# A hybrid decoder layer on one core: output projection by operand rows for six of eight sets, token tiles for the last two

### Which function is being tuned?

```python
n = rms_norm(h, norm_mix_w)
y_conv, y_ssd = conv_heads(n @ w_in), ssd_heads(n @ w_in)      # each 1024 wide
h = h + concat(y_conv, y_ssd) @ w_out                          # 2048 x 1024
n = rms_norm(h, norm_ffn_w)
top_vals, top_idx = lax.top_k(n @ router_w + router_b, 4)      # of 32 experts
gates = softmax(top_vals)
for each expert e, over the rows routed to it:
    gu = xb @ w_gate_up[e] + b_gate_up[e]                      # 1024 x 2048
    act = glu * sigmoid(1.702 * glu) * (lin + 1)               # both clipped at 7
    y += (act @ w_down[e] + b_down[e]) * gate                  # 1024 x 1024
out = rms_norm(h + y, norm_final_w)
```

### What does the change do?

Five parts.

1. Sets 4 and 5 join the sets that run set by set. Sets 6 and 7 alone run tile by tile, and the tail of tile `m-1` stands between the halves of tile `m`'s sets (`halves`). Nothing is picked inside the tiles.
2. SP loads expert 0's pieces earlier, by the new order of `wout_used`: 2 and 6 at 5; 3, 7 and 10 at 6; 4 and 8 at 7; 5, 9 and 11 at 8. The loads of `x` for tiles 2 and 3 follow `h2_ready`.
3. The first two experts' rows are picked turned: `pick(m)` has 128 columns of `h2` as the stationary operand and the 192 chosen slots of both experts moving, for eight column blocks, four tiles: 32 products of 192 columns in banks 0 to 3. There is no copy and no `turn_picked`. To have the columns of `h2` in the order in which the experts want them, the host permutes the columns of `w_out`, of `x` and the rows of `router_w` (`by_block`). DVE instructions that read `h2` beside rows in natural order are cut into four of 256 columns each (`scaled`, `rows`).
4. `gate_up(FIRST)` now uses banks 5 to 7 and `gate_up(SECOND)` banks 0 to 2, behind `gu_free`.
5. On DVE `scaled(2)` and `scaled(3)` come after the first expert's rows. The exponentials of the gates and `gated` are done once for all tiles, after them. ACT takes all exponentials last.

```diff
@@ SP
-            for m in range(TT):
-                if m == TT - 1:
-                    for n in range(4):
-                        sp.wait_ge(wout_used, 5 + n)
-                        for q in (2 + n, SLOTS + n):
-                            sp.dma_start(slot(q), one_piece(0, q)).then_inc(w_in[q], 16)
...
-                sp.wait_ge(n2_ready, m + 1)
-                sp.dma_start(n2_d[m * P:(m + 1) * P, :], n2b[:, m % 2, :]).then_inc(n2_out[m % 2], 16)
+            for used, free_slots in ((5, (2, 6)), (6, (3, 7, 10))):
+                sp.wait_ge(wout_used, used)
+                for q in free_slots:
+                    sp.dma_start(slot(q), one_piece(0, q)).then_inc(w_in[q], 16)
+            for m in range(2):
+                sp.wait_ge(h2_ready, m + 1)
+                sp.dma_start(x_res[:, m, :], xrow_d[(m + 2) * P:(m + 3) * P, :]).then_inc(x_res_in[m], 16)
...
+            normed(0)
+            normed(1)
+            for used, free_slots in ((7, (4, 8)), (8, (5, 9, 11))):
...
+            normed(2)
+            normed(3)
@@ ACT
+            for m in range(TT):
+                square(m)
+                turned_rows(m)
+                part_sums(m)
+                root(m)
@@ DVE
-                v.scalar_tensor_tensor(n2b[:, m % 2, :], h2[:, m, :], small[:, m:m + 1], w_ffn, ALU.mult, ALU.mult
-                                       ).then_inc(n2_ready, 1)
+                for l in range(LANES):
+                    ins = v.scalar_tensor_tensor(lane_of(n2b[:, m % 2, :], l), h2_lane(m, l), small[:, m:m + 1], lane_of(w_ffn, l),
...
+            for m in range(1, TT):
                 residual(m)
+                choose(m - 1)
+                mean(m)
+                place(m - 1)
+                over_root(m)
+                if m == 1:
+                    scaled(1)
             choose(3)
             place(3)
-            scaled(3)
...
             turned_in(x0T, 0)
...
+            scaled(2)
+            scaled(3)
+            gated()
...
-            activations(0, 0, False)
+            activations(0, 0, False, at=5)
...
-            activations(1, 1, at=5)
+            activations(1, 1)
...
             def rows(m):
                 dve.wait_ge(yk_in[1][m], 16)
...
+                for l in range(LANES):
+                    steps.done(v.scalar_tensor_tensor(lane_of(o_sb[m], l), lane_of(yk(m, 1)[:, 0, :], l), gate[2], h2_lane(m, l),
                                                       ALU.mult, ALU.add))
@@ PE
-            for r in range(2, 4):
+            for r in range(2, 6):
                 for m in range(TT):
                     ins = out_proj(r, m)
                 ins.then_inc(wout_used, 1)
...
+            def pick(m, b0=0, b1=KC):
+                pe.wait_ge(chosen_ready, max(4, 2 * m + 2))
+                for b in range(b0, b1):
+                    ins = mm(turned[:, b, 0:2 * BLOCK], token_columns(m, b), chosen[:, m, :, :].rearrange("p e s -> p (e s)"),
+                             start=m == 0 and b % 2 == 0, stop=m == TT - 1, skip_group_check=True)
+                    if m == TT - 1 and b % 4 == 3:
+                        ins.then_inc(first_done, 1)
...
             for m in range(1, TT):
+                out_proj(6, m, (0,))
+                n2_transposes(m - 1)
+                ins = out_proj(6, m, (1,))
+                if m == TT - 1:
+                    ins.then_inc(wout_used, 1)
+                logit_parts(m - 1)
                 if m > 1:
                     rank(m - 2)
+                out_proj(7, m, (0,))
+                logits(m - 1)
+                out_proj(7, m, (1,)).then_inc(wout_used if m == TT - 1 else out_done, 1)
...
-            gate_up(FIRST, x=x0T, between=lambda: turn_picked(2))
+            pe.wait_ge(xT_half, 1)
+            gate_up(FIRST, x=x0T, at=5, between=lambda: pe.wait_ge(xT_half, 2))
...
-            gate_up(SECOND, at=5)
+            gate_up(SECOND)
```

More of the change, by code:

```diff
@@ L875, in _, with square @@
                 y_high(2 * r + 1)
-            def root(m, between=None):
+            def square(m):
                 act.wait_ge(h2_ready, m + 1)
                 a.activation(junk, h2[:, m, :], ACT.Square, accum_out=small[:, m:m + 1]).then_inc(h2_ss, 1)
[L880 to L883, removed]
             def turned_rows(m):
@@ L887, in turned_rows, with part_sums @@
                 act.wait_ge(lanes_done, m)
[L888 to L894, removed]
+                a.copy(n2T.rearrange("p c t -> p (c t)"),
+                       bank[:, 2 * m:2 * m + 2, :].rearrange("p a b -> p (a b)")).then_inc(n2T_ready, 1)
+            def part_sums(m):
                 act.wait_ge(lanes_done, m + 1)
@@ L897, in route, with root @@
                 a.copy(lane_sums, bank[:, 2 * m, 0:P]).then_inc(part_ready, 1)
-                act.wait_ge(top_ready, m + 1)
[L899 to L913, removed]
+            def root(m):
+                act.wait_ge(rs_raw, GROUPS + 1 + m)
+                a.activation(small[:, m:m + 1], small[:, m:m + 1], ACT.Sqrt).then_inc(rs_root, 1)
+            for m in range(TT):
[3 more added lines that the diff above has]
+                root(m)
+            for m in range(TT):
+                act.wait_ge(top_ready, m + 1)
+                a.activation(gates[:, m * TOPK:(m + 1) * TOPK], top[:, m * 8:m * 8 + TOPK], ACT.Exp, bias=soft[:, m:m + 1],
+                             accum_out=soft[:, TT + m:TT + m + 1]).then_inc(gate_e, 1)
             act.wait_ge(gmT_done, 1)
@@ L1705, in _, with out_proj @@
             pe.wait_ge(yc_ready, 2 * TT + 2)
-            def out_proj(r, m):
+            def out_proj(r, m, halves=(0, 1)):
                 pe.wait_ge(out_lo_ready, r + 1)
                 pe.wait_ge(y_lo_ready, 2 * r + 2)
-                for e in range(2):
+                for e in halves:
                     t = 2 * r + e
@@ L1827, in _ @@
             logits(3)
-            pick_first(2, 0)
-            pick_first(2, 1)
+            pick(1, 2)
+            pick(2, 0, 2)
             rank(3)
-            pick_second(2, 0)
-            pick_first(3, 0)
-            pick_first(3, 1).then_inc(first_done, 1)
+            pick(2, 2)
             counts()
-            pick_second(2, 1)
-            turn_picked(1)
+            pick(3)
             def lanes(first_bank, width, x, at, w, first, last):
@@ L1868, in gate_up @@
                     lanes(at, 2 * FF_LANE, x, q, extra[q] if apart else slot(q), q == 0, q == GU - 1).then_inc(gu_used, 1)
-                    if between is not None and q == 4:
+                    if between is not None and q == 3:
                         between()
```

173 lines of the change are left out of this document (64 added, 109 removed).

### What did one profiled run look like?

The page is one execution under the profiler, slowest core; times in us unless marked ns, Lnnn a source line. Parts: engine busy times, 40 slices in busy tenths (PEclk is TensorE's granted clock), DMA queues, the critical chain, the costliest instruction groups (busy, mean ns, idle before and its releaser), DMA issues.

```text
span 1496.9 us, 37253 instructions
## 1 busy us (share of the span) xinstructions
PE 1474.9 (99%) x15435; PEld 799.8 (53%) x15435; DVE 618.4 (41%) x1269; ACT 255.5 (17%) x348; POOL 331.6 (22%) x518
## 2 busy tenths in 40 slices
PE   9999999999999999999999999999999999999997
PEld 7998998977873333344334433344333443334443
DVE  6767988868445411232112321122211322112326
ACT  4533433356231000000000000000000000000002
POOL 1000000000022242223222332223322233222330
PEclk9999999999999999999999999999999999999999
DMA  4642232331438999999999999999999999999977
GB/s 143 252 156 85 113 113 112 134 119 59 166 108 326 387 421 422 424 420 418 420 423 419 418 418 419 422 420 422 417 419 420 418 415 421 416 421 419 416 311 284
DMA packets 53991, 484.27 MB, mean 324 GB/s; under 512 B 14590, under 2 KB 15234, under 8 KB 21570
## 3 DMA queue, kind: packets, MB, share of 16 engines
q1 hardware_dynamic: 38690, 459.13, 74.7%
q0 software_dynamic: 15264, 24.63, 4.4%
HBM read 467.54 MB, written 25.00 MB: 329 GB/s over the span
## 4 chain that ended last, share of the span: by engine, by line
PE 74%; DMA 19%; DVE 4%; issue 1%; ACT 1%; POOL 0%; SPq 0%; DVEq 0%; POOLq 0%; ACTq 0%
PE bank L1844 47%; DMA ring<-in_moe 16%; PE bank L1525 15%; PE bank L1716 6%; DMA n_scratch<-reg_b 1%; DVE w_lo L978 1%; DMA ring<-in_w_in 1%; PE bank L1544 1%; PE bank L1653 1%; PE bank L1656 1%; PE bank L1668 0%; PE bank L1922 0%; PE bank L1654 0%; PE bank L1683 0%; DVE reg_tq L1068 0%
## 5 line engine op out<-in xcount | busy, mean ns | idle before, releaser
L1844 PE MATMUL bank<-ring,moe_f 128*32 128x512 f32 (+1 forms) x12216 | 986.5, 485 | 5.3 <-DMA ring<-in_moe 4.0
L1844 PEld LDWEIGHTS bank<-ring,moe_f 128*32 128x32 f32 x12216 | 395.4, 110 | 595.4 <-issue 434.4
L1421 DVE STREAM_TRANSPOSE moe_f<-bank 128x768 f32<-128x768 f32 x32 | 31.5, 983 | 618.9 <-PE bank L1844 611.9
L1525 PE MATMUL bank<-n_hi,w_hi 128*128 128x258 f32 (+2 forms) x608 | 190.6, 313 | 2.7 <-DVE w_lo L978 2.7
L1525 PE MATMUL bank<-n_lo,w_hi 128*128 128x258 f32 (+2 forms) x608 | 186.3, 306 | 0.0
L1525 PE MATMUL bank<-n_hi,w_lo 128*128 128x258 f32 (+2 forms) x608 | 186.3, 306 | 0.0
L637 POOL DMA_INDIRECT moe_f<-n_scratch,idx_next x96 | 100.8, 1050 | 263.4 <-DVE moe_f L1403 238.5
L922 ACT ACTIVATE moe_f<-moe_f 128x768 f32<-128x768 f32 x32 | 27.0, 844 | 719.6 <-DVE moe_f L1425 719.6
L1525 PEld LDWEIGHTS bank<-n_hi,w_hi 128*128 128x128 f32 x608 | 114.4, 188 | 10.7 <-issue 3.0
L1525 PEld LDWEIGHTS bank<-n_lo,w_hi 128*128 128x128 f32 x608 | 114.5, 188 | 6.8 <-issue 1.7
L1525 PEld LDWEIGHTS bank<-n_hi,w_lo 128*128 128x128 f32 x608 | 114.5, 188 | 5.5
(11 more groups left out here) (293 smaller groups left out, 1055.8 us busy)
## 6 DMA issues: line engine op xcount, KB each, us to landing
ring<-in_moe SPq DMA_DIRECT2D x184, 2048.0 KB, 21.8
ring<-in_w_in SPq DMA_DIRECT2D x24, 1024.0 KB, 5.7
ring<-in_moe SPq DMA_DIRECT2D x13, 1024.0 KB, 12.1
expert_rows<-reg_k POOLq DMA_DIRECT2D x8, 1024.0 KB, 6.4
ring<-in_w_out SPq DMA_DIRECT2D x8, 1024.0 KB, 4.9
ring<-expert_rows SPq DMA_DIRECT2D x8, 1024.0 KB, 12.1
ring<-acs_scratch SPq DMA_DIRECT2D x4, 1024.0 KB, 6.9
idx_raw<-slot_table POOLq DMA_DIRECT2D x140, 0.8 KB
```

The costliest lines, as they stand in the source:

```text
L1421: v.transpose(glu.rearrange("p b (g r) -> p g b r", g=GRANULES), gate).then_inc(gate_raw, 1)
L1525: ins = mm(out, w[:, n % 2, c * P:(c + 1) * P], x[:, c, first:first + width], start=c == 0 and m == 0, stop=c == KC - 1 and m == 2)
L1844: ins = mm(out[l * LANE:(l + 1) * LANE, g * width:(g + 1) * width], x[:, at, g * LANE:(g + 1) * LANE], w[:, l * width:(l + 1) * width], st ...
```

### How long did it take before?

| | |
|---|---|
| median of 3 runs | 1499.95 us (1499.34 to 1501.9) |
| the profiled execution's own time | 1498.53 us |
| its span, first to last instruction | 1496.9 us |
| PE busy | 1474.9 us, 99% of the span |
| DVE, ACT, POOL busy | 618.4, 255.5, 331.6 us |
| granted clock of PE | 0.999 |
| HBM read | 467.54 MB |

### Faster or slower?

The kernel now needs 0.7% less time.

The changed kernel takes 1489.53 us (median of 8 runs, 1488.39 to 1490.14), the kernel before 1499.71 on the same chip: ratio 0.993, 95% interval 0.9919 to 0.9941, or 10.2 us faster (8.8 to 12.1). The forecast was 1491.0, 9.0 faster.

The account below looks back on a forecast made before the run. Bound: PE's start of the experts and the weight backlog behind it, from a late restart of loads. 4.5 + 0.8 - 1.5 + 2.2 + 3.8 - 0.8 = 9.0 us faster, 1491.0 us; range 1489 to 1493.5.

Parts of the forecast that it names:

- Two regimes: Expert loop: PE sets the pace until pairs take 25 us to land, then weights do; avoiding this second regime saves 3.8 us.
- Start of the landing times: Weight pairs in the expert loop: landing in 7 to 9 us at 510 to 560, 21 to 23 at the end.
- Expert 0's start: End of projection and tail: projection ends at 446.6, tail takes 13.4, expert 0 starts at 460.1 us, 4.5 earlier.
- The picks: Tail after the projection: 32 products of 192 columns at 0.33 us each, 10.6 us in all, loads hidden.
- The rival's 6.8 us of loads: Picks in the tail: 107 ns show per weight load, start 6.8 us later, 1498; its rival (picks cost more) had 0.12.
- What was costed at next to nothing: Projection tiles: stalls between h2 and its transposes, with half a set in place of one, cost 0.1 us in all.
- the 3.8 us: Projection: it ends 3.8 us earlier because four pick_first leave the tiles.
- Between experts 0 and 1: PE's list there: turn_picked gone, 0.8 us won; the second gate-up's wait for gu_free, 1.5 us lost.
- From there to the loop: Before the second expert's loop: PE's wait of 2.19 us for weights is gone, 2.2 won.
- The restart: SP's queue: stores take 3 to 4 us in place of 19; piece 3 of expert 1 goes out about 475, 12.5 earlier.
- The end: Last part on DVE: splitting 1024-column instructions into four costs 0.42 us each, 0.8 lost for tiles 2 and 3.
- PE's start: PE reaches its expert loop 4.5 + 0.8 - 1.5 + 2.2 = 6.0 us earlier.

Follow-up runs that it names:

- third: The changed kernel with piece 3 of the second expert, and all pairs behind it, held until gu_used 8 in place of 4: 1492.12 us.
- fourth: The changed kernel with pieces 2, 6, 3, 7 and 10 of expert 0 issued only at wout_used 7, with 4 and 8: 1501.05 us.
- eighth experiment: Kernel before with sets 4, 5 set by set, earlier loads, old picks; residual(m + 1) ahead of place(m), turned rows copied before the wait for the mean: 1496.49 us.
- fifth: The changed kernel without the second expert's wait for gu_free, run a second time: 1488.52 us.
- second: The changed kernel without the wait for gu_free, and piece 3 of the second expert issued ahead of SP's wait for the block list: 1488.3 us.
- seventh experiment: The changed kernel without the wait for gu_free, with scaled(2) and scaled(3) moved into DVE's idle times, ahead of the first expert's rows: 1489.0 us.
- sixth experiment: The kernel before with sets 4 and 5 set by set, the tail between half sets and the earlier loads; old picks and engine lists kept: 1501.94 us.
- first experiment: The changed kernel without the second expert's wait for gu_free: 1487.66 us.

### Why was the prediction right, point by point?

- **Two regimes.** Right. Landing grows by 0.5 us an expert in every run in which it could be read, and the weight loads enter the chain at 1249.93 when the restart is put off (third) and at 1133.77 when the loads are late (fourth). The loop is 923.0 to 924.0 us wherever the restart is 36.7 us or more ahead of it, and 925.5 to 927.5 at 33. Forecast 3.8, measured 4.0 in the changed kernel and 3.1 in the eighth experiment. "Ahead" is counted from a loop start that the waits in between move as well. Counted from the second expert's first product, the restart is 0.5 us late in the kernel before and 0.9 late in the fourth (loops of 927.1 and 927.5 us), 2.1 early in the third (925.5), 5.6 in the fifth (923.8) and 8.2 in the changed kernel (923.1); at 10.0 to 10.7 the loop gets no shorter (923.0 to 924.0).
- **Start of the landing times: mis-sized.** Forecast 7 to 9 us at the start and 21 to 23 at the end, measured 11.8 and 24.4. The working took each microsecond of an earlier restart as one less of backlog. That fails below some 11 us: with 36.7 to 41.7 us ahead the landing stays at 11.1 to 12.6. Pairs that wait for their slots are shown for the changed kernel at 476 to 480 us only, and for the lower rate behind 492 us no cause is shown. The second regime never came in the changed kernel, as forecast, but with 0.6 us to spare, not 2 to 4; in experiments 2, 5, 7 and 8 it came for the last one or two experts.
- **Expert 0's start.** Forecast 4.5 earlier, measured 3.15, or 3.75 without the offset of 0.6. The projection ends at 447.7 (forecast 446.6, so 0.5 late without the offset), since small waits for `h2` cost more than the 0.1 allowed: 1.6 us in four waits ahead of the transposes, one of them behind the projection. The prediction's reason for 0.1, that before nothing stalled there, is a misreading: the kernel before has three such waits, 1.1 us. The tail took 13.7 (forecast 13.4).
- **The picks.** Forecast 0.33 us a product of 192 columns, measured 2.68 to 2.70 for eight, 0.335. The rival's 6.8 us of loads, an estimate, are not seen: each of these products has new weights and the same 128 rows. The Trainium skill ("TensorE: Matmul & The Clock Gate", Part 3, The mechanism) says that a load overlaps running products only when the row groups differ; the same section also lets a load go ahead when it is for the background weight buffer, which the prediction left out.
- **What was costed at next to nothing.** The price of the tail with half a set in front of it was put at 0.1 us, with DVE's and ScalarE's work in the gap. That holds only for the new lists of these two engines; with the old ones it is 4.8 us of waits (sixth experiment), and expert 0 starts 5.9 us later than with the two lists mended (473.00 against 467.10, eighth). The prediction named neither reordering as something on which the 3.8 us rested.
- **Between experts 0 and 1.** `turn_picked` gone, as forecast. The wait for `gu_free` idles PE for 1.68 us. The second expert's products start 2.2 us after the first's last, against 0.5 before: 1.75 lost, forecast 1.5. The first experiment won 1.85 back. From there to the loop 2.6 us were won, forecast 2.2.
- **The restart.** Forecast 475, measured 476.29, or 475.7 without the offset. The stores took 4.4 to 5.1 us in place of the 3 to 4 assumed and of 19.02, the block list 6.0.
- **The end: wrong sign.** Forecast 0.8 lost, measured 0.8 won. The split instruction costs what was said (L1490 x4, 1.67 us, against 1.28). What the sum lacked is the scatter of an expert's rows ahead of it, whose duration is 1.6 us shorter, first before, then after:

```profile
1459.08 4.17 DMA expert_rows<-moe_f,idx_now
```

```profile
1450.16 2.53 DMA expert_rows<-moe_f,idx_now
```

The gather behind it is the same (5.05 and 5.06). This scatter takes 3.8 to 4.2 us in the three kernels with the old picks (before, 6, 8) and 2.4 to 3.0 in the seven others; why is not shown. The other differences in the table's column "rest" come from two more things. In the sixth and the eighth PE's first products there run at the lower clock, 1.7 us more. In the second and the seventh DVE waits longer for gathered rows: 12.53 and 21.42 us of that gather stand in their chains, against some 5 in the others.

So PE's start gave 4.9 us at the loop in place of 6.0, the loop 4.0 in place of 3.8, and the rest 0.8 in place of -0.8: two errors of opposite sign left 9.7 against 9.0, and that part of the hit is luck.

### What carries over to other kernels?

In a loop where transfers are a little slower than the engine they feed, look at how long the same transfer takes from issue to landing early and late: the growth per turn and the level at which the engine waits tell how much an earlier start of the queue can be worth. They do not tell from where on it is worth nothing; here that was some 11 us of landing time, and only runs showed it. A store that gates the next loads should be issued when the queue ahead of it is empty; making its data sooner was no help otherwise (seventh experiment). When less work stands between a result and its reader, check the list of the engine that makes the result: the slack that hid its order may be what was removed.

### What did the runs show of the hardware?

A store of 512 KB, issued behind ten weight pieces, took 19.02 us; with most of the pieces landed it took 4.4 to 5.1 (changed kernel). Idle time of PE can cost more than its length. Windows of the fourth experiment behind the idle of 6.03 us, then of the sixth behind that of 2.02 us (the clock is the third number from the right):

```profile
489.00:492.00 3.00, 2.44 (x12) 0.68 (x16) 0.78 (x1) 0.00 (x0) 0.30 (x2) 0.50 0.46 33
492.00:495.00 3.00, 3.00 (x24) 0.94 (x20) 0.00 (x0) 0.00 (x0) 2.39 (x3) 0.63 0.65 246
```

```profile
436.00:438.00 2.00, 1.34 (x9) 1.35 (x9) 0.75 (x2) 1.35 (x3) 1.36 (x2) 0.76 0.35 51
438.00:440.00 2.00, 2.00 (x7) 1.62 (x6) 0.64 (x2) 1.99 (x3) 1.68 (x2) 0.50 0.79 242
```

The granted clock is 0.50 there, PE's lower level of 1.2 GHz, and 24 products took 5.06 us in place of 2.78: 2.3 us on top of the 6.03. Behind the changed kernel's idle of 1.68 us it stayed at 1.00, and so it did behind the 2.19 of the earlier trace rows, as a window of the kernel before shows:

```profile
501.00:503.00 2.00, 2.00 (x24) 0.56 (x20) 0.00 (x0) 0.00 (x0) 0.00 (x0) 1.00 1.05 435
```

The same is seen in the last part, where PE idles for gathered rows. In the eighth experiment the granted clock falls behind 1.97 us, and eight products take 5.37 us; in the kernel before it stays at 1.00 behind 2.57 us (from 1468 to 1471), and they take 3.67. PE's list and a window of the eighth, then PE's list before:

```profile
1465.11 5.37 PE L1925 MATMUL bank<-ring,moe_f 128*128 128x512 f32 x8 [1.97 <-DMA ring<-expert_rows]
```

```profile
1467.00:1470.00 3.00, 3.00 (x6) 1.21 (x5) 2.51 (x2) 0.00 (x0) 0.00 (x0) 0.58 1.00 423
```

```profile
1468.87 3.67 PE L1922 MATMUL bank<-ring,moe_f 128*128 128x512 f32 x8 [2.57 <-DMA ring<-expert_rows]
```

The length of the idle alone does not tell the cases apart.
